# Nine reordered waits of TensorE in a transformer kernel in split float32

**Profile.** How to read it: one execution, slowest core, us unless ns; L and a number is a source line. 1 busy time by engine, 2 the same in 40 slices (tenths; PEclk the granted TensorE clock), 3 DMA queues, 4 the chain that set the end, 5 groups by cost and what they waited for, 6 DMA issues and landing times.

```text
span 2407.6 us, 28281 instructions
## 1 busy us (share of the span) xinstructions
PE 2356.1 (98%) x11185; PEld 1957.5 (81%) x11185; DVE 1718.2 (71%) x1549; ACT 1417.9 (59%) x1404; POOL 13.3 (1%) x15
## 2 busy tenths in 40 slices
PE   9999999998999999999999999989999999999998
PEld 7788888887788888888888888877878888887887
DVE  6655554856899998999898989866466556547555
ACT  5444444664777777777777777744645445554442
POOL 1000000000000000000000000000000000000000
PEclk9999999998999999999999999989999999999999
DMA  7455555433899999999999999854334554433552
GB/s 283 151 175 175 194 191 175 158 123 140 325 374 366 350 363 372 367 350 365 373 362 352 361 369 368 311 195 173 117 136 178 185 188 181 169 111 146 196 186 105
DMA packets 81746, 587.32 MB, mean 244 GB/s; under 512 B 9248, under 2 KB 9392, under 8 KB 11088
## 3 DMA queue, kind: packets, MB, share of 16 engines
q1 hardware_dynamic: 80896, 582.11, 65.0%
q0 software_dynamic: 720, 3.41, 0.4%
HBM read 584.42 MB, written 1.05 MB: 243 GB/s over the span
## 4 chain that ended last, share of the span: by engine, by line
PE 92%; DVE 5%; ACT 2%; issue 1%; DMA 0%; SPq 0%; DVEq 0%; ACTq 0%
PE U L1645 14%; PE U L1647 14%; PE U L1646 14%; PE Y L1645 13%; PE Y L1647 13%; PE Y L1646 13%; DVE w_lo L1015 2%; PE T L1895 1%; PE Y L1865 1%; PE T L2120 1%; PE T L1790 1%; ACT w_hi L649 1%; PE U L1881 1%; PE Y L1868 1%; DVE x_lo L1067 0%
## 5 line engine op out<-in xcount | busy, mean ns | idle before, releaser
L1015 DVE TENSOR_TENSOR w_lo<-raw,w_hi 128x2048 fp32r<-128x2048 f32 x214 | 489.0, 2290 | 225.5 <-ACT w_hi L649 225.4
L649 ACT ACTIVATE w_hi<-raw 128x2048 fp32r<-128x2048 f32 x214 | 409.8, 1921 | 241.1 <-PE Y L1647 118.5
L1645 PE MATMUL U<-w_hi,x_hi 128*128 128x512 f32 x1312 | 515.7, 393 | 9.1 <-DVE w_lo L1015 2.7
L1647 PE MATMUL U<-w_lo,x_hi 128*128 128x512 f32 x1312 | 511.4, 390 | 0.0
L1646 PE MATMUL U<-w_hi,x_lo 128*128 128x512 f32 x1312 | 511.2, 390 | 0.0
L1442 DVE TENSOR_TENSOR w_lo<-arena,w_hi 128x2048 fp32r<-128x2048 f32 x192 | 438.0, 2292 | 48.9 <-ACT w_hi L898 48.0
L898 ACT ACTIVATE w_hi<-arena 128x2048 fp32r<-128x2048 f32 x192 | 368.2, 1919 | 102.0 <-PE U L1647 67.9
L1645 PE MATMUL Y<-w_hi,t_hi 128*128 128x512 f32 x1000 | 397.3, 397 | 3.2 <-DVE t_lo L1471 1.8
L1647 PE MATMUL Y<-w_lo,t_hi 128*128 128x512 f32 x1000 | 391.0, 391 | 0.0
L1646 PE MATMUL Y<-w_hi,t_lo 128*128 128x512 f32 x1000 | 390.4, 390 | 0.0
L1442 DVE TENSOR_TENSOR w_lo<-raw,w_hi 128x2048 fp32r<-128x2048 f32 x144 | 329.2, 2292 | 41.8 <-ACT w_hi L898 41.8
(11 more groups left out here) (245 smaller groups left out, 2152.6 us busy)
## 6 DMA issues: line engine op xcount, KB each, us to landing
arena<-in_w_expert SPq DMA_DIRECT2D x192, 1024.0 KB, 5.2
raw<-in_w_expert SPq DMA_DIRECT2D x144, 1024.0 KB, 5.4
raw<-in_w_layer SPq DMA_DIRECT2D x126, 1024.0 KB, 4.8
raw<-in_w_first SPq DMA_DIRECT2D x88, 1024.0 KB, 4.9
arena<-in_mem SPq DMA_DIRECT2D x2, 1024.0 KB, 4.9
arena<-in_gv POOLq DMA_DIRECT2D x1, 1536.0 KB, 10.5
h<-in_x SPq DMA_DIRECT2D x2, 512.0 KB, 5.7
raw<-in_w_first SPq DMA_DIRECT2D x2, 512.0 KB, 5.7
```

What stands on the lines that cost most here:

```text
L649: act.activation(w_hi[:, s, :], raw[:, s, :], ACT.Copy).then_inc(hi_ready, 1)
L1015: dve.tensor_tensor(w_lo[:, s, :], raw[:, s, :], w_hi[:, s, :].bitcast(F32), ALU.subtract).then_inc(lo_ready, 1)
L1645: pe.matmul(acc, a_hi, b_hi, start=first, stop=False)
L1647: return pe.matmul(acc, a_hi, b_lo, start=False, stop=last)
```

**Old kernel.**

| what | us |
|---|---|
| median of three runs (2409.25 to 2410.26) | 2410.04 |
| the profiled execution's own time | 2409.41 |
| its span | 2407.6 |
| PE busy (98% of the span) | 2356.1 |
| PEld busy (81%) | 1957.5 |
| DVE busy (71%) | 1718.2 |
| ACT busy (59%) | 1417.9 |

**Computes.**

```python
def mixer_a(x, w_in, v_norm_g, w_spatial, b_spatial, w_out):
    uv = jax.nn.gelu(x @ w_in, approximate=False)
    u, v = jnp.split(uv, 2, axis=-1)
    v = rms_norm(v, v_norm_g)
    ...
    v = jnp.einsum('gij,bcjgd->bcigd', w, v) + b_spatial.T[None, None, :, :, None]
    return (u * v.reshape(B, S, A_HALF)) @ w_out

def swiglu(x, w_in, w_out):
    a, b = jnp.split(x @ w_in, 2, axis=-1)
    return (jax.nn.silu(a) * b) @ w_out

def moe_swiglu(x, w_router, w_in, w_out):
    ...
    for e in range(N_EXPERTS):
        y = y + gates[:, e:e + 1].astype(xt.dtype) * swiglu(xt, w_in[e], w_out[e])

def hybrid_layer(x, mem, pos, g_mix, w_in, w_pa, w_pb, w_pm, w_o, g_mem, w_mkv, g_mlp, w_up, w_down):
    h = rms_norm_2(x, g_mix)
    z = h @ w_in
    ...
    o_m = memory_attn(q_m * scale, rms_norm_2(mem, g_mem), w_mkv)
    y = (gates[:, :, 0] * (o_a @ w_pa) + gates[:, :, 1] * (o_b @ w_pb)
         + gates[:, :, 2] * (o_m @ w_pm))
    x = x + y @ w_o
    hm = rms_norm_2(x, g_mlp)
    return x + jnp.square(jax.nn.relu(hm @ w_up)) @ w_down
```

**Change tried.** The first layer's weight slots are numbered from 0 again, and its first three units are loaded one by one as the last expert units are split. The last expert's down product runs by column halves (`e_down_last`), and its output is rounded, subtracted and scattered by halves. ScalarE and VectorE prepare one unit less before the last hidden state, and the first layer unit before the last output. `keep_warm` matmuls, whose sums nobody reads, are put behind the scatters and the first turn. In the layers, the upper half of each group of q goes out on ScalarE instead of VectorE; ScalarE takes one weight unit ahead of the memory's square root, VectorE one ahead of the turned attention output. The spatial gating cycles through four banks instead of two. The first gate projection waits for the evacuation of `av` 4 instead of `av` 5, and the second last output unit of the dense block no longer waits for the last hidden chunk.

```diff
-LANDED = [16 * (n // RING + 1) for n in range(N_FIRST + N_LAYER)]
+SLOT = [n % RING for n in range(N_FIRST)] + [n % RING for n in range(N_LAYER)]
+LANDED = [16 * SLOT[:n + 1].count(s) for n, s in enumerate(SLOT)]
...
+        def spatial_bank(j):
+
+            return (T[:, 0, 0:A_GD], T[:, 1, 0:A_GD], Y[:, 2, 0:A_GD], Y[:, 3, 0:A_GD])[j % 4]
...
-            units = sp.snap(passes * N_EU + E_RAW)
-            sp.wait_ge(e_lo, units)
+            units = sp.snap(passes * N_EU + (E_RAW - RING + 1))
             for l in range(DEPTH):
                 for u in range(N_FIRST, N_FIRST + N_LAYER):
+                    if l == 0 and u < N_FIRST + RING:
+                        sp.wait_ge(e_lo, units + (u - N_FIRST))
...
-                        e_ahead(EU["dn", g - 1, 1])
+                        e_ahead(EU["dn", g - 1, 1] - (1 if g == N_STEP - 1 else 0))
...
+            act.wait_ge(e_used, passes * N_EU + 1)
+            hi(N_FIRST, 0)
+            act.wait_ge(e_half, passes)
+            act.activation(ye_hi[:, 0:BANK], Y[:, 0, :], ACT.Copy).then_inc(e_last_hi, 1)
             act.wait_ge(e_used, passes * N_EU + RING)
-            output()
+            act.activation(ye_hi[:, BANK:D], Y[:, 1, :], ACT.Copy).then_inc(e_last_hi, 1)
...
                     if c == 2:
+                        ahead(("in", 3, 0), l)
                         root("Mem", NT, l)
...
                 ahead_gate(0)
+                act.wait_ge(s_zero, 2)
+                for g in range(4):
+                    act.wait_ge(t_filled, filled(("qT2", g), l))
+                    act.activation(qz[HD:P, 4 * g + 1:4 * g + 4:2, :], turned_heads("qT2", g, 1), ACT.Copy,
+                                   scale=HD ** -0.5).then_inc(odd_done, 1)
                 evac_gate(0)
...
-                        e_ahead(EU["dn", g - 1, 1])
+                        e_ahead(EU["dn", g - 1, 1] - (1 if g == N_STEP - 1 else 0))
...
-            output_lo(npass * N_EXP + 1)
+            lo(N_FIRST, 0)
+            for b in range(2):
+                c = slice(b * BANK, (b + 1) * BANK)
+                dve.wait_ge(e_last_hi, b + 1)
+                dve.tensor_tensor(ye_lo[:, c], Y[:, b, :], ye_hi[:, c].bitcast(F32), ALU.subtract).then_inc(e_last, 1)
...
+                    back = npass * (N_EXP * E_SCAT)
+                    dve.wait_ge(e_scat, back + (t + 1))
                     add_gated(N_EXP - 1, 2 * t, Y[:, 2 * t, :])
+                    dve.wait_ge(e_scat, back + (t + 3))
                     return add_gated(N_EXP - 1, 2 * t + 1, Y[:, 2 * t + 1, :])
...
-                    for half in range(2):
-                        r = slice(half * HD, (half + 1) * HD)
-                        last = dve.tensor_scalar(qz[r, 4 * g + half:4 * g + 4:2, :],
-                                                 T[r, T_BANK["qT2", g], :].rearrange("p (k n) -> p k n", k=2),
-                                                 HD ** -0.5, None, ALU.mult)
-                    last.then_inc(t_done, 1)
+                    dve.tensor_scalar(qz[0:HD, 4 * g:4 * g + 4:2, :], turned_heads("qT2", g, 0),
+                                      HD ** -0.5, None, ALU.mult).then_inc(t_done, 1)
...
                 softmax(ITEMS2, lambda i: ahead_gate(min(4 + i, 10)), finish2, l)
+                ahead_gate(11)
...
+                        if (t, m) == (0, 1) and split is not None:
+                            pe.wait_ge(t_done, filled(split, l))
...
+                        if (name, c) == ("au", 1):
+                            pe.wait_ge(proj_out, proj(("av", NA - 1)))
...
-                pe.wait_ge(t_done, filled((name, c, 1) if chunks == 4 else (name, c), l))
+                if per == 2:
+                    pe.wait_ge(t_done, filled((name, c, 1), l))
+                else:
+                    pe.wait_ge(t_done, filled((name, c - 1), l))
...
                     if j < 2:
-                        bank = fill(("sp", j))
-                    else:
-                        pe.wait_ge((sp_v, sp_a)[j % 2], j // 2)
-                        bank = T[:, T_BANK["sp", j], :]
-                    pe.matmul(bank[:, 0:A_GD], wsr[:, t, g, :], v_a[:, t, g * A_GD:(g + 1) * A_GD], start=True, stop=True)\
+                        fill(("sp", j))
+                    elif j >= 4:
+                        pe.wait_ge((sp_v, sp_a)[j % 2], j // 2 - 1)
+                    pe.matmul(spatial_bank(j), wsr[:, t, g, :], v_a[:, t, g * A_GD:(g + 1) * A_GD], start=True, stop=True)\
                         .then_inc(t_filled, 1)
...
-            pe.wait_ge(proj_out, proj(("av", NA - 1)))
+            pe.wait_ge(proj_out, proj(("av", NA - 2)))
...
+                def e_down_last():
+
+                    g = N_STEP - 1
+                    pe.wait_ge(e_tlo, step0 + N_STEP)
+                    for i in range(2):
+                        k = EU["dn", g, i]
+                        r = expert_slot(k)
+                        pe.wait_ge(e_lo, base + (k + 1 + E_RAW))
+                        for n in range(2):
+                            for q in range(2):
+                                c = 4 * (g % 2) + 2 * i + q
+                                w = slice(q * D + n * BANK, q * D + (n + 1) * BANK)
+                                last = products(Y[:, n, :], t_hi[:, c, 0:SLOTS], t_lo[:, c, 0:SLOTS], w_hi[:, r, w], w_lo[:, r, w],
+                                                False, i == 1 and q == 1)
+                            if (i, n) == (1, 0):
+                                last.then_inc(e_half, 1)
+                        last.then_inc(e_used, 1)
...
-                e_down(N_STEP - 1, (0, 1))
+                e_down_last()
...
-            pe.wait_ge(e_y, passes * N_EXP + 1)
             pe.wait_ge(e_comb, passes * N_EXP + 1)
             pe.wait_ge(e_glo, passes * (4 * N_EXP))
-            for j in range(E_SCAT):
-                put_back(j, Y[:, j, :])
+            for n in range(2):
+                pe.wait_ge(e_last, n + 1)
+                for t in range(NT):
+                    put_back(2 * t + n, Y[:, 2 * t + n, :])
+                keep_warm(1 + n)
 
             for l in range(DEPTH):
                 if l == 0:
                     turn_first("nX", h, h_tile("X", l), l)
+                    keep_warm(6)
...
+                        if (name, g) in (("qT2", 2), ("qT2", 3)):
+                            pe.wait_ge(odd_done, odd_no("qT2", g - 2, l))
+                        if (name, g) in (("kT2", 0), ("kT2", 1)):
+                            pe.wait_ge(odd_done, odd_no("qT2", g + 2, l))
```

More of the change, by code:

```diff
@@ L467, in program @@
         e_yhi = sem("e_yhi")
+        e_half = sem("e_half")
+        e_last_hi = sem("e_last_hi")
+        e_last = sem("e_last")
         e_y = sem("e_y")
@@ L533, in turned_heads, with odd_no @@
             return T[half * HD:(half + 1) * HD, T_BANK[name, g], :].rearrange("p (k n) -> p k n", k=2)
-        def odd_no(name, g):
-            return (0 if name == "kT" else 4) + g + 1
+        def odd_no(name, g, l=0):
+            return {"kT": 0, "qT": 4, "qT2": 8 + 4 * l}[name] + g + 1
         def token_tile(g):
@@ L565, in unit_slot, with expert_slot @@
         def unit_slot(u):
-            return u % RING
+            return SLOT[u]
+        def expert_slot(k):
+            return k % RING
         def e_raw(k):
@@ L787, in spatial @@
                     act.wait_ge(t_filled, filled(("sp", j)))
-                    act.activation(v_a[:, t, g * A_GD:(g + 1) * A_GD], T[:, T_BANK["sp", j], 0:A_GD], ACT.Identity,
+                    act.activation(v_a[:, t, g * A_GD:(g + 1) * A_GD], spatial_bank(j), ACT.Identity,
                                    bias=sml[:, G_BT + g:G_BT + g + 1]).then_inc(sp_a, 1)
@@ L894, in e_hi_next @@
                     nonlocal k
-                    s = unit_slot(k)
+                    s = expert_slot(k)
                     act.wait_ge(e_loaded[k % E_RAW], ld + (k // E_RAW + 1) * 16)
@@ L938, in _ @@
             passes = act.value_load(npass_i[0:1, 0:1], min_val=1, max_val=2)
+            act.wait_ge(e_used, passes * N_EU + 1)
+            hi(N_FIRST, 0)
+            act.wait_ge(e_half, passes)
+            act.activation(ye_hi[:, 0:BANK], Y[:, 0, :], ACT.Copy).then_inc(e_last_hi, 1)
             act.wait_ge(e_used, passes * N_EU + RING)
-            output()
+            act.activation(ye_hi[:, BANK:D], Y[:, 1, :], ACT.Copy).then_inc(e_last_hi, 1)
             for l in range(DEPTH):
-                at[0] = max(at[0], N_FIRST) if l == 0 else at[0] - N_LAYER
+                at[0] = N_FIRST + 1 if l == 0 else at[0] - N_LAYER
                 while at[0] < N_FIRST + AHEAD - 1:
@@ L1221, in _ @@
                 dve.wait_ge(t_filled, filled(("sp", j)))
-                dve.tensor_scalar(v_a[:, t, g * A_GD:(g + 1) * A_GD], T[:, T_BANK["sp", j], 0:A_GD],
+                dve.tensor_scalar(v_a[:, t, g * A_GD:(g + 1) * A_GD], spatial_bank(j),
                                   sml[:, G_BT + g:G_BT + g + 1], None, ALU.add).then_inc(sp_v, 1)
@@ L1499, in _ @@
```

(18 more changed lines are left out.)

**Estimate beforehand.** TensorE, busy for 98% of the span, was taken as the bound, so gains come from its 51 us idle or lower clock. 8 + 2.8 + 3.7 + 2 = 16.5 us off 2410 gave 2393.5; predicted 2394, range 2389 to 2400.

**Effect.** Run time went down by 1.1%.

The kernel after takes 2383.34 us, the median of four runs (2383.23 to 2383.55), against 2410.01 us for four runs of the kernel before beside it. The ratio is 0.9892, with a 95% interval from 0.9881 to 0.9904. Of the runs in the experiments further down, one of the eight with the hand-over alone took 11644.98 us, for a reason that no trace shows, and is left out of that kernel's median and interval.

What follows compares the result with a forecast made beforehand.

Steps and rivals of the forecast that it cites:

- The hand-over from the last expert to the first layer: From 1566 to 1590 us, 6.8 us idle and part of the busy time at lower clock; 8 us counted back.
- the filler matmuls: At the hand-over, they should keep most of TensorE's clock; no separate size given.
- The queries on two engines: Queries of the two layers cost 3.8 us; four waits should lose about 0.7 each, so 2.8 us come back.
- the start of the gate projection, the last output product of the dense block: Idle time of 1.4 us there should vanish nearly whole; part of a 3.7 us term.
- The waits for weight remainders: Of 7.3 us, the longest, 2.3, is not touched; moving weight work ahead in both layers wins 2 of the rest.
- The spatial gating: Idle time of 1.1 us there should vanish nearly whole; part of a 3.7 us term.
- A new wait further on: Some gain comes back as new waits, as VectorE sets the pace right after the hand-over; pulls towards the upper end.
- The layer's first weights, moved ahead of the last output: First weight unit could land late, holding TensorE up with low clock for first projections: about 2416 us; slower 0.01.

**Why the prediction was right in its sites and too small in its sum.**

The prediction was 2394 us, with a range from 2389 to 2400; the kernel took 2383.34 us. The direction and the places were right, but a gain of 16.5 us was summed up where the span of the profiled executions shrank by 26.2 us. Four terms of the sum held and two did not. The gain at a single place is read from two traces laid side by side: by how much more the n-th product of two rounded parts starts earlier behind the place than ahead of it.

**The hand-over from the last expert to the first layer: right.** The prediction gave 8 us, from 6.8 us of idle time and some low clock. The traces gain 8.7 us there, the largest single part. TensorE's idle time fell to 1.5 us and the clock stayed at 1.00 where it had been 0.85, 0.84 and 0.50. With the hand-over alone the kernel took 2402.1 us against 2409.5, and its trace gained 8.8 us at that place; by the times it is worth 7.5. The prediction leaned on the filler matmuls to keep the clock; that was too much credit. Without them the kernel took 2384.4 us against 2383.3, no clear difference by the intervals. The trace then shows one short spell of lower clock and ends 0.8 us later. Part of the fall in idle time is also only filler work: from 1568 to 1578 us TensorE stood still for 2.4 us without the fillers and for 1.0 with them.

**The queries on two engines, the start of the gate projection, the last output product of the dense block: right.** They gained 2.9, 1.5 and 1.7 us in the traces against 2.8, 1.4 and 1.4 predicted. None of the three was run alone.

**The waits for weight remainders: this step failed, and it is the main error.** VectorE subtracts each weight unit's rounded part from the unit, and TensorE waits for what remains. The prediction read the row "7.3 us, 5 times, longest 2.3", took the 2.3 for a single wait that the change doesn't touch, and allowed 2 us for the rest. A subtraction of 2.30 us does stand at the kernel's start, at 14.38 us, where the change does nothing. But that is the duration of every such subtraction (2290 ns on average over 214 of them), not the mark of one place. Three of the five waits in the kernel before, the first of them at its start:

```profile
16.73 0.50 PE L1645 MATMUL U<-w_hi,x_hi 128*128 128x512 f32 x1 [0.99 <-DVE w_lo L1015]
...
1769.62 0.50 PE L1645 MATMUL U<-w_hi,t_hi 128*128 128x512 f32 x1 [2.29 <-DVE w_lo L1015]
...
2174.29 0.77 PE L1645 MATMUL U<-w_hi,t_hi 128*128 128x512 f32 x1 [2.29 <-DVE w_lo L1015]
```

The wait at the start lasted 0.99 us. Two of the five were 2.29 us long, both at the second unit of the layers' output projection, one in each layer, and the change removes both. TensorE arrived there just as VectorE began to subtract, so it stood through the whole operation. One line that moves this subtraction into an earlier gap of VectorE brought the kernel before from 2409.5 to 2402.9 us, 6.7 us by itself; TensorE's products moved by 2.5 us in the first layer and about 4 in the second. With the memory part (the other two waits, 0.90 and 0.86 us; 2.1 us gained in the traces, not run alone) the term is 8.1 us instead of 2.

The surplus over two times 2.29 us is the clock. Windows of the kernel before over the two projection waits (granted clock third from the end):

```profile
1767.00:1774.00 7.00, 4.71 (x21) 3.66 (x20) 6.97 (x6) 0.71 (x1) 0.00 (x0) 1.00 0.46 165
...
2172.00:2179.00 7.00, 4.71 (x15) 3.80 (x15) 6.17 (x6) 0.39 (x1) 0.00 (x0) 0.76 0.51 186
```

Both hold 2.29 us of idle time, but only behind the second did the clock fall. It cost about 1.5 us more there, which the sum didn't have. Which of the two waits is followed by a fall differs between traces (with the hand-over alone the clock was 0.76 behind both), so this part of the gain is luck.

**The spatial gating: this step was undersized.** The prediction took 1.1 us, the sum of TensorE's waits that the profile lists there. With two banks, pairs of products started 1.69 us apart, with four 1.29 us apart: 0.4 us for each of seven further pairs, 2.8 us. With the four banks alone the kernel took 2406.6 us against 2409.5, and its trace gained 2.8 us at that place. The records overlap: with four banks one pair's row lasts 1.45 us while the next starts after 1.29. So the list of waits showed only 0.16 us of each 0.4 us that was lost.

**What was feared hardly came.** A new wait further on, because VectorE sets the pace behind the hand-over, shows as 0.6 us at the second unit of the first projection, and the gain grows again at the next sites. The layer's first weights, moved ahead of the last output, landed in time. ScalarE waits 0.84 us for them and rounds them at 1562.54, before it needs to touch the output at 1566.14:

```profile
1562.54 1.92 ACT L661 ACTIVATE w_hi<-raw 128x2048 fp32r<-128x2048 f32 x1 [0.84 <-DMA raw<-in_w_layer]
...
1566.14 0.60 ACT L954 ACTIVATE qz_r<-Y 128x512 fp32r<-128x512 f32 x1 [1.69 <-PE Y L1669]
```

So the main cause of the 26.7 us is time in which TensorE stood still, or ran at its lower level just after: 8.7 us of it at the hand-over and 6.0 at the output projection of the two layers. Added up, the three parts that ran alone (the one line, the hand-over, the four banks) give 6.7 + 7.5 + 2.9 = 17.1 us, and the parts read from the traces alone (gate projection, dense block, q, memory) 8.2 us; 25.3 of 26.7 us are so accounted for. The four runs of the kernel before behind the 26.7 all lay high, from 2409.25 to 2410.26 us; against the median of 23 later ones, 2409.53, the change gives 26.2 us.

**What to carry to other kernels.**

A row of waits with a total, a count and a longest value holds several places: find each of them in the timeline before one is set aside, and never take a duration that is common to all operations of a kind as the mark of one place. Where two engines take turns on few buffers, price the change by the start-to-start pace of the products, before against what TensorE alone would need, not by the idle time in the list. And when VectorE's queue reaches an operation only as its consumer arrives, the whole operation is exposed: moving it into an earlier gap can cost one line and gain nearly as much as a large rebuild (here 6.7 us against 7.5).

**What the runs showed of the hardware that was not expected.**

TensorE's clock does not answer to the same wait in the same way every time. The wait of 2.29 us at the output projection occurs twice in each of the three traces that still have it. Over 7 us that hold the wait and what follows it, the granted clock was 1.00 in the first layer and 0.76 in the second in the kernel before, again 1.00 and 0.76 with the four banks alone, and 0.76 in both with the hand-over alone. A wait of 2.2 us in the first expert is another case: the 7 us around its end were at 1.00 in the kernel before and at 0.76 with the four banks alone and with the hand-over alone, though the waits some 10 us ahead of it differ a little between these traces. A fall costs some 1.5 us: matmuls that otherwise follow each other after 0.23 us then come after 0.43.

Time and clock go together in the runs as well. Of the 23 later runs of the kernel before, nine took 2407.03 to 2408.11 us at a mean granted clock of 0.993 or 0.994, twelve 2409.53 to 2410.58 us at 0.991 or 0.992, and two lay between. So single executions of this one kernel differ by up to 3.6 us, and the longer ones ran at the lower mean clock. The four runs of the kernel after lay within 0.3 us, all at 0.995; that its fewer waits make the narrower range was not tested. The Trainium skill ("TensorE: Matmul & The Clock Gate", Part 1) says that the number of matmuls at the low level at a kernel's start differs from run to run of the same kernel. No run here shows the start by itself; the mean clock over the whole kernel does differ between runs of one kernel, from 0.991 to 0.994.
